# The building of W spread over 32 act steps from step 88, in place of 48 steps from step 64

### Which function is being tuned?

```python
def peer_ffn(h, peer_wq, peer_keys, peer_u, peer_v):
    q = (hf @ peer_wq).reshape(t, PEER_HEADS, 2, PEER_HALF)
    s = jnp.einsum('thpd,hpkd->thpk', q, peer_keys)
    s1, i1 = lax.top_k(s[:, :, 0], PEER_TOPK)
    s2, i2 = lax.top_k(s[:, :, 1], PEER_TOPK)
    cand = s1[..., :, None] + s2[..., None, :]          # 16 x 16 a head
    best, pos = lax.top_k(cand.reshape(...), PEER_TOPK)
    idx = i1[pos // 16] * N_KEYS + i2[pos % 16]
    gates = jax.nn.softmax(best, axis=-1)
    act = gelu(einsum('td,thkd->thk', x, peer_u[idx]))
    return einsum('thk,thkd->td', gates * act, peer_v[idx])
```

### What does the change do?

The loops of 12 steps, four in number, become four loops of 8 steps, and they begin at step 88, not 64. The turning of the routing results stands after step 85, not 61. Thus the groups that follow a step are always four. Until step 88 GpSimd makes the low parts. After the rounds 8 act steps are left, not 16; in them the first two loads of W stand after steps 121 and 122 (before: 114 and 117), and the first four loads of activations after 123 to 126 (before: 119 to 122). `groups(s)` is unchanged and gives `range(s * 32 // ROUND, (s + 1) * 32 // ROUND)`.

```diff
-        ROUND = 12
+        ROUND, LEAD, ROUNDS = 8, 88, 4
+        W_END = LEAD + ROUNDS * ROUND
...
# SyncE
-            with sp.Fori(0, 16) as it:
+            with sp.Fori(0, LEAD // 4) as it:
...
-            with sp.Fori(0, 4) as it:
+            with sp.Fori(0, ROUNDS) as it:
                 for s in range(ROUND):
-                    load_row(Step(it, ROUND, 64 + s))
-                    store_act(Step(it, ROUND, 64 + s))
-                    if s % 3 == 2:
-                        h = s // 3
+                    load_row(Step(it, ROUND, LEAD + s))
+                    store_act(Step(it, ROUND, LEAD + s))
+                    if s % 2 == 1:
+                        h = s // 2
...
-            for n in range(112, 128):
+            for n in range(W_END, KEYS):
                 load_row(alone(n))
                 store_act(alone(n))
-                if n in (114, 117):
-                    load_w((n - 114) // 3, (n - 114) // 3)
-                if 119 <= n < 123:
-                    load_act(n - 119, n - 119)
+                if n in (W_END + 1, W_END + 2):
+                    load_w(n - W_END - 1, n - W_END - 1)
+                if W_END + 3 <= n < W_END + 7:
+                    load_act(n - W_END - 3, n - W_END - 3)
...
# GpSimd
-            with pool.Fori(0, 16) as it:
+            with pool.Fori(0, LEAD // 4) as it:
                 for s in range(4):
                     low_rows(pool, nc.gpsimd, Step(it, 4, s + 1))
...
# ScalarE
-                if n == 61:
+                if n == LEAD - 3:
                     for j in range(3):
                         act.wait_ge(turned, j + 1)
...
-                    high(Step(it, ROUND, 64 + s + 1))
-                    gelu(Step(it, ROUND, 64 + s))
+                    high(Step(it, ROUND, LEAD + s + 1))
+                    gelu(Step(it, ROUND, LEAD + s))
...
# VectorE
-                    low_rows(dve, nc.vector, Step(it, ROUND, 64 + s + 1))
+                    low_rows(dve, nc.vector, Step(it, ROUND, LEAD + s + 1))
...
# TensorE
-                if n == 61:
+                if n == LEAD - 3:
                     pe.wait_ge(gate_ready, 1)
...
-                    act_step(Step(it, ROUND, 64 + s))
+                    act_step(Step(it, ROUND, LEAD + s))
                     for g in groups(s):
```

More of the change, by code:

```diff
@@ L427, in _ @@
             for s in range(2):
-                sp.wait_ge(act_stored[s], 16 * (56 + 1))
-            for n in range(112, 128):
+                sp.wait_ge(act_stored[s], 16 * (W_END // 2 + 1))
+            for n in range(W_END, KEYS):
                 load_row(alone(n))
                 store_act(alone(n))
-                if n in (114, 117):
-                    load_w((n - 114) // 3, (n - 114) // 3)
-                if 119 <= n < 123:
-                    load_act(n - 119, n - 119)
+                if n in (W_END + 1, W_END + 2):
+                    load_w(n - W_END - 1, n - W_END - 1)
+                if W_END + 3 <= n < W_END + 7:
+                    load_act(n - W_END - 3, n - W_END - 3)
             for s in range(2):
@@ L506, in _ @@
             pool.sem_inc(b_ready, 1)
-            with pool.Fori(0, 4) as it:
+            with pool.Fori(0, ROUNDS) as it:
                 pool.wait_ge(now_ready, it + 1)
@@ L711, in _ @@
             nc.scalar.preload_act_table(ACT.Gelu)
-            with act.Fori(0, 15) as it:
+            with act.Fori(0, LEAD // 4 - 1) as it:
                 for s in range(4):
@@ L715, in _ @@
                     gelu(Step(it, 4, s))
-            for n in range(60, 64):
+            for n in range(LEAD - 4, LEAD):
                 high(alone(n + 1))
                 gelu(alone(n))
-                if n == 60:
+                if n == LEAD - 4:
                     act.wait_ge(picked, 1)
@@ L727, in _ @@
                         nc.scalar.copy((i1T, i2T, gT)[j][:, :], ps[:, 4 + j, :]).then_inc(turned_out, 1)
-            with act.Fori(0, 4) as it:
+            with act.Fori(0, ROUNDS) as it:
                 for s in range(ROUND):
-                    high(Step(it, ROUND, 64 + s + 1))
-                    gelu(Step(it, ROUND, 64 + s))
+                    high(Step(it, ROUND, LEAD + s + 1))
+                    gelu(Step(it, ROUND, LEAD + s))
                     for g in groups(s):
@@ L745, in high_p @@
                 nc.scalar.copy(p_hi[:, s % 2, :], p_full[:, s % 2, :]).then_inc(ph_ready, 1)
[L747 to L751, removed]
+            for n in range(W_END, KEYS):
                 high(alone(n + 1))
                 gelu(alone(n))
-                if n == 125:
+                if n == KEYS - 3:
                     high_p(0, 0, free=True)
@@ L1003, in _ @@
             dve.wait_ge(turned_out, 3)
-            with dve.Fori(0, 4) as it:
+            with dve.Fori(0, ROUNDS) as it:
                 dve.drain()
@@ L1034, in low_p @@
                                         ALU.subtract).then_inc(pl_ready, 1)
[L1036 to L1039, removed]
+            for n in range(W_END, KEYS):
                 low_rows(dve, nc.vector, alone(n + 1))
-                if n == 124:
+                if n == KEYS - 4:
                     product(0, 0, 16, 16)
-                if n == 126:
+                if n == KEYS - 2:
                     low_p(0, 0)
@@ L1287, in act_step @@
                 ins.then_inc(step_done, 1)
-            with pe.Fori(0, 15) as it:
+            with pe.Fori(0, LEAD // 4 - 1) as it:
                 for s in range(4):
                     act_step(Step(it, 4, s))
-            for n in range(60, 64):
+            for n in range(LEAD - 4, LEAD):
                 act_step(alone(n))
-                if n == 61:
+                if n == LEAD - 3:
                     pe.wait_ge(gate_ready, 1)
@@ L1302, in _ @@
             pe.sem_inc(w_done, DEPTH)
-            with pe.Fori(0, 4) as it:
+            with pe.Fori(0, ROUNDS) as it:
                 for s in range(ROUND):
-                    act_step(Step(it, ROUND, 64 + s))
+                    act_step(Step(it, ROUND, LEAD + s))
                     for g in groups(s):
@@ L1313, in _ @@
                         ins.then_inc(w_done, 1)
-            with pe.Fori(0, 4) as it:
-                for s in range(4):
-                    act_step(Step(it, 4, 112 + s))
+            for n in range(W_END, KEYS):
+                act_step(alone(n))
             pe.wait_ge(w_tile_out, T // 4 + DEPTH)
```

### Where does the old version spend its time?

One profiled execution on the slowest core, in us unless ns is written; L12 is line 12 of the kernel. 1 busy time (PEld: TensorE's weight loads), 2 busy tenths in 40 slices (PEclk: granted clock), 3 DMA queues, 4 the chain that ended last, 5 costly groups with the idle time before them and its releaser, 6 DMA issues.

```text
span 2412.9 us, 31742 instructions
## 1 busy us (share of the span) xinstructions
PE 2214.4 (92%) x10551; PEld 1800.9 (75%) x10552; DVE 1414.5 (59%) x2712; ACT 810.5 (34%) x1125; POOL 834.4 (35%) x708
## 2 busy tenths in 40 slices
PE   7999399899879999998099999999999999999996
PEld 3888266668648888886078888888888888888885
DVE  4599957765450688888845555542444444444445
ACT  3322034453332322222045555542222222222222
POOL 2444326535442344443078988940000000000001
PEclk9999769999989999999599999999999999999998
DMA  7222212104310344443045554555566556655561
GB/s 284 88 87 88 87 35 87 72 18 157 134 41 36 105 146 145 148 144 118 0 140 186 185 196 176 206 199 183 183 196 198 193 186 199 197 194 183 192 196 61
DMA packets 153516, 341.95 MB, mean 142 GB/s; under 512 B 10352, under 2 KB 76272, under 8 KB 143216
## 3 DMA queue, kind: packets, MB, share of 16 engines
q1 hardware_dynamic: 153456, 341.15, 41.3%
HBM read 271.90 MB, written 69.21 MB: 141 GB/s over the span
## 4 chain that ended last, share of the span: by engine, by line
PE 65%; issue 14%; DVE 12%; POOL 5%; DVEq 2%; DMA 1%; ACT 0%; POOLq 0%; SPq 0%; ACTq 0%
PE ps L1332 29%; PE ps L1285 15%; PE ps L1159 7%; DVE conv_acc L841 5%; POOL st_lo L330 5%; PE ps L1311 5%; PE ps L1112 2%; PE ps L1101 2%; PE ps L1135 2%; DVE probs L896 1%; DVEq L843 1%; PE ps L1174 1%; PE ps L1102 1%; DVE small L892 1%; DVE x L296 1%
## 5 line engine op out<-in xcount | busy, mean ns | idle before, releaser
L330 DVE TENSOR_TENSOR st_lo<-raw,st_hi 128x1024 fp32r<-128x1024 f32 x191 | 236.2, 1237 | 618.9 <-ACT st_hi L699 618.9
L699 ACT CAST st_hi<-raw 128x1024 fp32r<-128x1024 f32 x255 | 269.0, 1055 | 488.6 <-PE ps L1332 488.5
L1285 PE MATMUL ps<-h_hi,st_hi 128*128 128x512 f32 x1024 | 403.4, 394 | 1.4 <-ACTq L709 1.2
L1285 PE MATMUL ps<-h_hi,st_lo 128*128 128x512 f32 x1024 | 398.9, 390 | 0.0
L1285 PE MATMUL ps<-h_lo,st_hi 128*128 128x512 f32 x1024 | 398.8, 389 | 0.0
L1332 PE MATMUL ps<-p_hi,st_hi 128*128 128x512 f32 x1024 | 398.5, 389 | 0.0
L1332 PE MATMUL ps<-p_hi,st_lo 128*128 128x512 f32 x1024 | 398.3, 389 | 0.0
L1332 PE MATMUL ps<-p_lo,st_hi 128*128 128x512 f32 x1024 | 398.3, 389 | 0.0
L513 POOL TENSOR_SCALAR one_b<-iota,now 128x128 f32<-128x128 f32 x512 | 335.7, 675 | 38.3 <-PE ps L1311 33.7
L294 POOL TENSOR_TENSOR ffn<-ffn,rstd 128x512 f32<-128x512 f32 x3 | 5.1, 1700 | 798.5 <-DVE rstd L784 798.5
L330 POOL TENSOR_TENSOR st_lo<-raw,st_hi 128x1024 fp32r<-128x1024 f32 x65 | 158.1, 2433 | 301.7 <-ACT st_hi L699 281.7
(11 more groups left out here) (246 smaller groups left out, 3338.2 us busy)
## 6 DMA issues: line engine op xcount, KB each, us to landing
raw<-expert_rows SPq DMA_DIRECT2D x256, 512.0 KB, 3.5
ring<-wchunks SPq DMA_DIRECT2D x60, 1024.0 KB, 4.8
act_dram<-act_out SPq DMA_DIRECT2D x128, 256.0 KB, 2.2
w_dram<-w_tile SPq DMA_DIRECT2D x16, 2048.0 KB, 7.3
w_in<-w_dram SPq DMA_DIRECT2D x32, 1024.0 KB, 8.3
act_in<-act_dram SPq DMA_DIRECT2D x128, 256.0 KB, 3.6
x<-xT SPq DMA_DIRECT2D x2, 2048.0 KB, 10.8
outT<-x SPq DMA_DIRECT2D x8, 256.0 KB, 2.0
```

What stands on the lines that cost most here:

```text
L330: ops.tensor_tensor(st_lo[:, step.c % 2, :], raw[:, step.c % 4, :], st_hi[:, step.c % 2, :].bitcast(fp32), ALU.subtract).then_inc(lo_ready ...
L699: nc.scalar.copy(st_hi[:, step.c % 2, :], raw[:, step.c % 4, :]).then_inc(hi_ready, 1)
L1285: ins = nc.tensor.matmul(ps[:, x, :], a, b[:, k, :], start=k == 0 and i == 0, stop=k == KD - 1 and i == 2)
```

### How fast was the old version?

| what | before |
|---|---|
| device time, median of 3 runs | 2431.95 us (2417.08 to 2438.9) |
| span of the profiled execution | 2412.9 us |
| its own device time | not listed beside the page; the fastest of the three runs is 4.2 us above its span |
| TensorE busy | 2214.4 us (92%) |
| VectorE busy | 1414.5 us (59%) |
| GpSimd busy | 834.4 us (35%) |
| ScalarE busy | 810.5 us (34%) |
| mean granted TensorE clock | 0.956 |

### What happened to the run time?

Change in run time: -1.4%.

| | before | after |
|---|---|---|
| device time, median of 4 runs | 2424.51 us | 2388.28 us |
| ratio of after to before | | 0.9858, 95% interval 0.9821 to 0.9895 |
| span of the profiled execution | 2412.9 us | 2380.5 us |
| device time of the profiled execution | not listed beside the page | 2382.33 us |
| mean granted TensorE clock | 0.956 | 0.969 |

One of the four runs of after, 2552.54 us at a mean clock of 0.827, is disturbed: the median of 2388.28 us counts it (the other three have a median of 2382.33 us), the ratio leaves it out. By the ratio the kernel is 1.4% faster, about 34 us, with 25 to 43 us as its interval.

The account below looks back on a forecast made before the run. TensorE was taken to bound the kernel around the change, except in its 75.5 us wait for the routing. Terms: -79 (hole and clock) + 52 (W stage) + 2 (tail) = -25 us, thus 2407 us, range 2392 to 2430 us.

Parts of the forecast that it names:

- The hole closes, since VectorE's missing 75.5 us become about 99 us beside GpSimd: TensorE's 75.5 us wait for the gates' last scaling: 24 act steps, 130 us, go before it; slowed VectorE's 99 us fit.
- The clock saves 3 to 4 us more, together 79 us: In and after the hole, granted clock 0.50 and 0.84: not cooling down saves 3 to 4 us, together -79 us.
- GpSimd sets the pace of the shorter stage: Building of W with 32 steps: TensorE needs 285 us, GpSimd still writes 512 one_b tiles, about 10.5 us a step.
- The stage takes 337 us, TensorE waits 52 us: Building of W: GpSimd's own 334 us and small effects of casts and hand-overs give 337 us; TensorE waits 52 us.
- The shorter tail costs 2 us: After W, 8 steps in place of 16 for the reloads of W and activations may cost 2 us.
- The clock may fall because TensorE pauses in each step, 2450 us: Strongest contrary case, W stage: at clock 0.75, 285 us become 380 us, 43 us above GpSimd's need; kernel 2450 us.

### Why was the prediction right in its direction and too small in its size?

The main cause: TensorE no longer waits for the routing. Before, it stood still for 75.5 us after act step 61, until VectorE had finished the top-16 searches and the gates (the routing). Now 24 act steps, 130 us of work that had to be done anyway, stand in front of that wait, and it has vanished. The stretch from the first act step to the first product of W is 76.8 us shorter than those 24 steps explain. With the wait alone put back after step 61, and the rest of the change left in, the kernel took 2459.34 us, where the kernel before took 2417.34 us and the changed kernel, by its ratio of 0.9858, would take 2383 us: 76 us more. From the first act step to the first out step its trace has 76.8 us more than that of the changed kernel.

Against that stand 39.3 us given back in the stage in which W is built: it took 323.9 us with 16 fewer act steps in it, against 371.3 us, and these steps alone are 86.7 us. In it GpSimd writes 512 one-hot tiles (`one_b`) whatever the number of act steps between them. With 48 steps TensorE was the slower one, with 32 it is GpSimd, and TensorE waits for `one_b`. With only the shorter stage, at its old place, the kernel was 39.3 us slower (2456.65 against 2417.34 us). With one tile in four taken from GpSimd, the changed kernel took 2347.15 us, 36 us less, and TensorE's waits for `one_b` were gone; the stage itself became 33.1 us shorter. So both terms are shown, and the net is 76.8 - 39.3 = 37.5 us on the trace, 34 us by the ratio of the timed runs (25 to 43).

Point by point:

- "The hole closes, since VectorE's missing 75.5 us become about 99 us beside GpSimd": right. The searches ended 409.5 us after the first act step before (1207.6 - 798.1) and 436.6 us after (1239.9 - 803.3), 27.1 us later, so the 76.4 us that ScalarE had waited for them became 76.4 + 27.1 = 103.5 us of work beside a busy GpSimd. With a move by 8 steps, 43.4 us, the wait shrank by 32.3 us only. The routing now stands ready and waits 27.8 us for ScalarE, which comes to the exponent of the gates in its fixed order after step 84: about five of the 24 steps weren't needed.
- "The clock saves 3 to 4 us more, together 79 us": a little too much. The granted clock is 1.00 where it was 0.50 and 0.84, but the whole term measured 76.8 us, 1.3 us above the wait alone. The clock was back soon: only from 1211 to 1216 us, the first 5 us after the wait, was it still 0.51, and over the 20 us up to the first product of W it was 0.88.
- "GpSimd sets the pace of the shorter stage": right, and shown.
- "The stage takes 337 us, TensorE waits 52 us": **this is the step that failed**, a term of the right kind that was mis-sized. It measured 323.9 us and 39.3 us. Two things were left out of the size. First, GpSimd's work shrinks with the number of VectorE casts beside it (the low part of the weights, one for each act step: VectorE subtracts one tile from another). Writing `one_b` took 335.6 to 335.7 us in the two kernels with 48 casts in the stage and 325.3 to 326.3 us in the three kernels with 32 casts and all tiles, about 0.6 us for each cast. Just as many tiles as there are casts took over 900 ns: 48 in the two, 32 in the three. I had counted the full 334 us and said that fewer casts "may help a little"; with GpSimd's waits for `now`, the token columns that VectorE copies for each round (3.7 us, not 4.5), the sum is 329.6 us, 7.4 us less than 337. Second, GpSimd starts 5.9 us ahead of the first product (1284.0 against 1289.9 us), behind an act step, so this much of its work lies outside the stretch that I had priced. 337 - 7.4 - 5.9 = 323.7 us, against 323.9 measured. These two parts are read from traces; no run took them apart.
- "The shorter tail costs 2 us" (the act steps left after W, beside which W and the activations are loaded back): it cost nothing. Its 8 steps took 45.2 us, 1.8 us above 43.4; the 16 steps before took 88.7 us, 2.0 us above 86.7.
- "The clock may fall because TensorE pauses in each step, 2450 us": it fell once, for some 3 us. With TensorE busy for 45 to 47 us of 50, five of the six 50 us windows from 1300 to 1600 us show 1.00 and one 0.97; in that one it was 0.71 from 1540 to 1545 us, after waits of 0.6 and 1.2 us close together at the change of a round. It cost nothing that shows: with the wait for the routing put back alone, the clock was 1.00 over the whole stage, which took 323.4 us beside 323.9.

The forecast charged 12.7 us too much for the stage and 2 us too much for the tail, and counted 2.2 us too much for the hole: -25 us in place of -37.5. The forecast of 2407 us and its range from 2392 us also stood on 2431.95 us for the kernel before, which with a fourth run had a median of 2424.51 us, 7.4 us less. Read as a gain, the range went from 2 to 40 us, and the 34 us of the ratio lie in it. So it took both, the stage that was priced too high and the lower time before, to put 2388.28 us 4 us below the range.

The Trainium skill bears on the casts. Its page "SBUF — State Buffer", in the section "SBUF: two separate sides", says that VectorE and GpSimd share one pair of ports as an exclusive lock, which a VectorE operation with two SBUF inputs takes against a GpSimd operation that reads SBUF, and that the one that comes second waits for the whole instruction. The trace agrees: the VectorE cast reads two tiles and takes 1.23 us, and a tile of `one_b` takes 604 ns in the median and up to 1659 ns. The median of `one_b` is 597 to 604 ns in all six traces, whether TensorE or GpSimd sets the pace; what the casts cost lies in the long tiles.

### What carries over to other kernels?

A long wait for a result that is needed late is closed by moving the wait behind work that doesn't need it; what the move costs is found by asking which engine is second in the stage that gets squeezed. Price that engine with its own busy time, its share of contention in the new mix, and from its own start, not from the bound engine's. Here a move by a third of the distance without squeezing (8 steps, rounds of 12) took 2386.78 us (ratio 0.9861, against 0.9858 for the whole change): it took only 32.3 us off the wait, but gave nothing back. So parts of a change are worth running alone.

### What did the runs show of the hardware?

The granted clock of TensorE hardly fell in the stage in which it paused in every step (busy 44.8 to 47.1 us of 50, single waits of at most 1.2 us): it was 0.99 from the first to the last product of W, with one fall of some 3 us, and 1.00 in the kernel with the wait for the routing put back. The pause of 75.5 us took it to 0.50, the level of 1.2 GHz. The short stage at its old place shows one such fall too (0.72 from 1319 to 1325 us), again after waits of 0.6 and 1.2 us. I had given a lasting fall some weight, and it didn't come.

VectorE's slower pace in the routing lies in a few operations. In the trace before, the searches take the same time beside GpSimd's low parts (1050 to 1121 us) and in the hole, where GpSimd, TensorE and the DMA queues rest (1136 to 1207 us); the sums of two tiles (`cand`) do not. The hole first, mean ns after the comma:

```profile
L975 DVE TENSOR_TENSOR cand<-tops 128x256 f32<-128x256 f32 x7 | 3.0, 426 | 0.5
L967 DVE MAX8 tops<-sc_now 128x8 f32<-128x128 f32 x12 | 3.5, 295 | 0.9
```

```profile
L975 DVE TENSOR_TENSOR cand<-tops 128x256 f32<-128x256 f32 x6 | 9.1, 1513 | 0.4
L967 DVE MAX8 tops<-sc_now 128x8 f32<-128x128 f32 x9 | 2.7, 295 | 0.7
```

Of the 32 `cand` operations of the act steps, the 12 that overlap a low part of GpSimd in time have a median of 2569 ns, the 20 others of 426 ns.

VectorE is slowed in the stage of W too when GpSimd never rests. The median of `one_a` was 336 ns before, where GpSimd waited 33.7 us of the stage, and 365 ns after. Tile `one_a` after:

```profile
L1015 DVE TENSOR_SCALAR one_a<-iota,now x512: 331/365/407, 1287.4 to 1611.5; 128x128 f32<-128x128 f32 x171
```

With three tiles in four for GpSimd it was 339 ns again. It was off the path here. Which part of the two operations gets in the other's way was not tried.
